# Sixteen floats between the high and the low half of a split operand

## The edit

The low half begins 16 floats (64 bytes) further behind the high half, in `xhl` and in `hidhl`, and the shifts of both halves together take other values for each use. All new shifts are multiples of 32 floats, as before. No instruction is added. The second block's use of `hidhl` and the mixer's use of `xhl` for its output keep the halves without a gap.

```diff
-SHIFT_X = {0: 0, 1: 32, 2: 0, 3: 0, 4: 32, 5: 0}
-SHIFT_HID = {0: 0, 1: 0, 2: 0, 3: 0}
+SHIFT_X = {0: 0, 1: 32, 2: 64, 3: 32, 4: 0, 5: 64}
+GAP = 16
+SHIFT_HID = {0: 0, 1: 64, 2: 32, 3: 0}
...
-        def halves_of(a, first, k):
+        def halves_of(a, first, k, gap=0):
             n = k * SEQ
-            return [a[:, first + i * n:first + (i + 1) * n].rearrange("p (k s) -> p k s", k=k) for i in range(2)]
+            return [a[:, first + i * (n + gap):first + i * (n + gap) + n].rearrange("p (k s) -> p k s", k=k)
+                    for i in range(2)]
...
-        hid_at = {f: halves_of(hidhl, SHIFT_HID[f], 2) for f in SHIFT_HID}
+        hid_at = {f: halves_of(hidhl, SHIFT_HID[f], 2, GAP) for f in SHIFT_HID}
         hidh, hidl = halves_of(hidhl, 0, 2)
-        rows_at = {u: halves_of(xhl, SHIFT_X[u], KD) for u in SHIFT_X}
+        rows_at = {u: halves_of(xhl, SHIFT_X[u], KD, GAP) for u in SHIFT_X}
```

## The program it belongs to

```python
def swiglu(x, w_gate, w_up, w_down):
    return (jax.nn.silu(x @ w_gate) * (x @ w_up)) @ w_down

for i in range(DEPTH):                       # 2
    x = x + 0.5 * swiglu(rms_norm(x, ffn1_norm[i]), ffn1_w_gate[i], ffn1_w_up[i], ffn1_w_down[i])
    h = rms_norm(x, mix_norm[i])
    proj = h @ w_in[i]                       # 1024 x 6160
    ...                                      # SSD mixer, dilated attention, w_out
    x = x + 0.5 * swiglu(rms_norm(x, ffn2_norm[i]), ffn2_w_gate[i], ffn2_w_up[i], ffn2_w_down[i])
```

## Baseline

| | |
|---|---|
| median of 3 runs | 2078.26 us (2073.81 to 2078.41) |
| span of the profiled execution, the only time recorded for it | 2074.6 us |
| TensorE busy | 2039.4 us, 98% |
| weight loads busy | 1891.6 us, 91% |
| VectorE busy | 1695.1 us, 82% |
| ScalarE busy | 1223.3 us, 59% |
| mean HBM traffic | 233 GB/s |

### Its profile

One profiled execution on the slowest core, in us unless ns is written; L12 is line 12 of the kernel. 1 busy time (PEld: TensorE's weight loads), 2 busy tenths in 40 slices (PEclk: granted clock), 3 DMA queues, 4 the chain that ended last, 5 costly groups with the idle time before them and its releaser, 6 DMA issues. The chain is left out here.

```text
span 2074.6 us, 37951 instructions
## 1 busy us (share of the span) xinstructions
PE 2039.4 (98%) x14911; PEld 1891.6 (91%) x14911; DVE 1695.1 (82%) x2106; ACT 1223.3 (59%) x1535; POOL 481.8 (23%) x254
## 2 busy tenths in 40 slices
PE   9999999999999999999999999999999999999997
PEld 9999999999999999999999999999877777777775
DVE  6787868668677887868667767998799999999998
ACT  5335565654334444565654336444478888888886
POOL 4994000007941992000008920000000000000000
PEclk9999999999999999999999999999999999999999
DMA  9775554257765774544257754445669999999994
GB/s 267 270 253 182 164 162 148 97 170 236 253 225 184 257 258 161 177 151 160 82 173 244 262 173 146 129 142 177 240 262 370 370 375 367 372 367 369 368 373 189
DMA packets 239229, 483.74 MB, mean 233 GB/s; under 512 B 10644, under 2 KB 179008, under 8 KB 222752
## 3 DMA queue, kind: packets, MB, share of 16 engines
q1 hardware_dynamic: 227168, 444.11, 61.1%
q0 software_dynamic: 11360, 37.21, 5.4%
q10 hardware_dynamic: 608, 1.12, 0.2%
HBM read 481.31 MB, written 1.09 MB: 233 GB/s over the span
## 5 line engine op out<-in xcount | busy, mean ns | idle before, releaser
L821 PE MATMUL misc<-xhl,ring_low 128*128 128x256 f32 x1568 | 437.3, 279 | 0.0
L820 PE MATMUL misc<-xhl,high_b 128*128 128x256 f32 x1376 | 384.9, 280 | 0.0
L822 PE MATMUL misc<-xhl,high_b 128*128 128x256 f32 x1376 | 383.7, 279 | 0.0
L821 PEld LDWEIGHTS misc<-xhl,ring_low 128*128 128x128 f32 x1568 | 294.7, 188 | 0.8
L3305 DVE TENSOR_TENSOR ring_low<-ring,high_b 128x2048 fp32r<-128x2048 f32 x128 | 287.0, 2283 | 0.6 <-issue 0.6
L2566 DVE TENSOR_TENSOR ring_low<-ring,high_b 128x2048 fp32r<-128x2048 f32 x92 | 252.2, 2780 | 12.6 <-ACT high_b L1919 12.3
L820 PEld LDWEIGHTS misc<-xhl,high_b 128*128 128x128 f32 x1376 | 259.5, 189 | 0.9
L822 PEld LDWEIGHTS misc<-xhl,high_b 128*128 128x128 f32 x1376 | 260.0, 189 | 0.0
L2279 ACT ACTIVATE high_b<-ring 128x2048 fp32r<-128x2048 f32 x124 | 235.7, 1914 | 34.1 <-DMA ring<-in_w_dram 33.3
L1807 POOL TENSOR_SCALAR arena<-arena,cact 128x1024 f32<-128x1024 f32 x56 | 223.3, 3987 | 5.7 <-DMA arena<-in_w_ada_dram 2.4
L1951 ACT ACTIVATE misc<-arena 128x256 f32<-128x256 f32 x66 | 25.7, 389 | 309.4 <-DVE arena L2618 309.4
(11 more groups left out here) (494 smaller groups left out, 5559.1 us busy)
## 6 DMA issues: line engine op xcount, KB each, us to landing
ring<-in_w_dram SPq DMA_DIRECT2D x128, 1024.0 KB, 7.7
ring<-in_w_in_dram SPq DMA_DIRECT2D x72, 1024.0 KB, 5.4
ring_d<-in_w_dram SPq DMA_DIRECT2D x128, 512.0 KB, 4.9
ring<-in_ffn_w_gate_dram SPq DMA_DIRECT2D x44, 1024.0 KB, 5.4
ring<-in_ffn_w_up_dram SPq DMA_DIRECT2D x44, 1024.0 KB, 9.0
ring_d<-in_ffn_w_down_dram SPq DMA_DIRECT2D x88, 512.0 KB, 7.0
arena<-in_w_ada_dram POOLq DMA_DIRECT2D x48, 512.0 KB, 4.9
ring<-in_w_out_dram SPq DMA_DIRECT2D x20, 1024.0 KB, 4.9
```

The lines of the kernel that those rows point to most:

```text
L820: pe.matmul(dst, wh, ml, start=start, stop=False, **kw)
L821: pe.matmul(dst, wl, mh, start=False, stop=False, **kw)
L822: return pe.matmul(dst, wh, mh, start=False, stop=stop, **kw)
```

## On the chip

The edit cost 0.84% of the run time.

The median is 2092.87 us against 2076.03 us before (four runs each); the ratio is 1.0084, 95% interval 1.0063 to 1.0106. Slower was forecast with 0.20; faster, at 2064 us, with 0.60. The span of the profiled execution went from 2074.6 to 2091.4 us, that is 16.8 us.

What follows compares the result with a forecast made beforehand. TensorE, busy 98% of the span, was taken to bound the kernel. 5000 slow products times 4.3 ns is 21 us, which would give 2057; two thirds of it, 14 us, gave 2064 us, range 2046 to 2089.

Steps and rivals of the forecast that it cites:

- TensorE sets the time: Whole kernel: TensorE is busy 98% of the span, and the change touches its operands.
- it runs at one of two paces at the same addresses and clock: Products with x's rows and the gated product: 112 against 116 ns each, at granted clock 1.00.
- A wait knocks the pace over, and it then stays: Same products: one short wait for a split weight, at 515.68 and 771.91 us, lies between the two paces.
- a phase between the moving stream and the weight load: Same products: the pace is a phase between the moving stream and the weight load behind it.
- One product of three at an even distance lets the fast phase come back: Triples, all odd before: one even product lets about 5000 slow products of some 8100 gain 4.3 ns each, 21 us at most.
- The gain of 14 us: Slow products: two thirds of 21 us, as part stays slow and 512-wide products gain less; faster had chance 0.60.
- The other side: Fast stretches: the even product collides every turn, slowing 3000 products by 4.3 ns, 13 us, hence 2091; slower had chance 0.20.

## Review

### Why the prediction was wrong

A triple here is the three products of one split pair of operands, and a distance is the one between the moving operand and the stationary one, in units of 64 bytes, odd or even.

The main cause: the gap of 64 bytes puts one product of each triple at another distance from its weights than the other two, and at an even one, and in no trace did such a triple take the fast time of 340 ns. Before, 912 triples ran at 340 ns; after, none did. With the gap alone the kernel took 2092.09 us (ratio 1.0065 to before), with the new shifts alone 2079.59 us (ratio 1.0003), and with a gap of 512 bytes, which leaves the three distances odd and alike up to whole multiples of 512 bytes, 2075.6 us (ratio 1.0005) with 1355 of 1788 feed-forward triples at 340 ns.

- *TensorE sets the time, and it runs at one of two paces at the same addresses and clock.* Right. The prediction read 112 and 116 to 118 ns from counts; the starts give 113.3 and 117.8 ns. Nearly all that was lost was lost here: the triples took 15.8 us more in all, and the span grew by 16.8 us.

- *A wait knocks the pace over, and it then stays.* Right in kind; a short pause can also turn it back. In the timeline of the kernel before (start, us, instruction), a product starts 180 ns after the one ahead of it, with no wait shown, instead of 118, and the fast pace begins:

```profile
689.35 0.28 PE L822 MATMUL misc<-xhl,high_b 128*128 128x256 f32 x1
...
689.70 0.28 PE L822 MATMUL misc<-xhl,high_b 128*128 128x256 f32 x1
689.82 0.34 PE L820 MATMUL acc<-hidhl,high_r 128*128 128x256 f32 x1
690.00 0.29 PE L821 MATMUL acc<-hidhl,ring_d_low 128*128 128x256 f32 x1
...
690.58 0.28 PE L820 MATMUL acc<-hidhl,high_r 128*128 128x256 f32 x1
...
690.92 0.28 PE L820 MATMUL acc<-hidhl,high_r 128*128 128x256 f32 x1
```

  Three products take 0.35 us ahead of the pause and 0.34 us behind it: 353 ns became 340. After the change the same pause does not bring the fast pace (timeline of the kernel after, the same products, 5.4 us later):

```profile
694.71 0.28 PE L824 MATMUL misc<-xhl,high_b 128*128 128x256 f32 x1
...
695.06 0.28 PE L824 MATMUL misc<-xhl,high_b 128*128 128x256 f32 x1
695.18 0.34 PE L822 MATMUL acc<-hidhl,high_r 128*128 128x256 f32 x1
695.36 0.28 PE L823 MATMUL acc<-hidhl,ring_d_low 128*128 128x256 f32 x1
...
695.95 0.28 PE L822 MATMUL acc<-hidhl,high_r 128*128 128x256 f32 x1
...
696.30 0.28 PE L822 MATMUL acc<-hidhl,high_r 128*128 128x256 f32 x1
```

  0.35 us on both sides. This reads as a draw: a pause sets the pace anew, and the addresses decide whether the fast one is among those that can come. That the pace is a phase between the moving stream and the weight load, as the prediction has it, no run shows; it stays an explanation.

- *One product of three at an even distance lets the fast phase come back.* This is the step that failed, and it was never read from a row: the rows showed that the pace can flip at fixed addresses, not which addresses allow the fast pace. The runs showed the contrary. With the gap alone and the old shifts, one even product of three, no triple was fast and the kernel took 2092.09 us. With all three products at an even distance nearly every feed-forward product took 120.0 ns and the kernel 2103.64 us, so the even distance frees nothing. With a gap of 128 bytes, all odd but unlike, the feed-forward stages had no fast triple either, and stood at 353.4 ns. The gain of 14 us counted on turning two thirds of the slow triples; none turned.

- *The other side: the even product pulls the fast stretches to the slow pace, 13 us, 2091 us.* This happened, with the right size: 912 lost triples times 13.3 ns are 12.1 us. Another 4.7 us came on top, which this side had at nothing. Of these, 3.6 us lie in the first block, where the second and fourth feed-forward stages fell below the old slow pace, to 357.8 and 357.3 ns a triple; 1.1 us came behind it, and no run shows why. That 2091 lies so near to 2092.87 is partly luck, since it was counted from 2078 us, and the kernel before has a median of 2076.03 with the fourth run. Which of the slower paces a stage takes is not fixed by the addresses either: with the gap and the old shifts x's rows have the same addresses in all four feed-forward stages, and the first stood at 353.3 ns a triple, the other three at 357.3 to 357.8. What the prediction lacked was a reason to prefer one side; its chances of 0.60 and 0.20 rested on the step above alone.

### What to carry to other kernels

Where TensorE is busy throughout and its step varies at one clock, count the products in windows of 20 us, and look for two paces before looking for waits. The addresses of the moving and the stationary operand can then be worth a per cent: here the kernels with all products of a triple at like, odd distances between moving and stationary operand (in units of 64 bytes) were the fast ones, and with all three at even distances the kernel was the slowest, 1.2% over the kernel before. A layout should be tried by a run that moves one thing, and judged by the share of fast triples in the trace, since the time also holds the luck of the draw.

### What the runs showed of the hardware

A 256-column product of split operands, behind its own weight load, started every 113.3, 117.8 or 120.0 ns on average over a triple, at a granted clock of 1.00 and with the same instructions. With like, odd distances both 113.3 and 117.8 ns occur at the same addresses; with a mixture of odd and even, each feed-forward stage held one step between 117.8 and 120.0 ns; with all three even, it was 120.0 in the feed-forward stages.

No run moved the weights, which begin at even units of 64 bytes, so the runs alone do not part the distance between the operands from the address of the moving one. The traces speak for the distance. In the mixer's output product the moving operands (the halves of its result y) stand at odd, like addresses throughout, but for 96 of its triples the high half of the weights lies in `in_z`, at an odd unit (1483), so that two of the three distances are even, and for 128 it lies in `ring_d_low`, at an even unit, with all three odd. In each of the eight traces none of the 96 was fast, and 70 to 72 of the 128 were. In the timeline of the kernel before, three products take 0.36 us with the one and 0.34 us with the other:

```profile
385.76 0.28 PE L822 MATMUL acc<-xhl,in_z 128*128 128x256 f32 x1
...
386.12 0.28 PE L822 MATMUL acc<-xhl,in_z 128*128 128x256 f32 x1
...
388.13 0.28 PE L822 MATMUL acc<-xhl,ring_d_low 128*128 128x256 f32 x1
...
388.47 0.28 PE L822 MATMUL acc<-xhl,ring_d_low 128*128 128x256 f32 x1
```

The Trainium skill, "TensorE: Matmul & The Clock Gate", section "Step-by-step: what each phase is for", says that loading the next tile's weights does not take SBUF read bandwidth from the running matmul. No run here parts the two reads; but the step grew by up to 6% (113.3 to 120.0 ns) when the moving operand was shifted by 64 bytes, so here the measurement decides: the relation of the two addresses matters. The same page of the Trainium skill, section "Back-to-back issue gap", gives 262 cycles for the isolated gap of a matmul of 256 columns at the full clock; the fastest step here, 113.3 ns at a granted clock of 1.00 (2.4 GHz), is 272.

The rest is less settled. Like distances matter for the moving operand: no feed-forward triple was fast with the low half 128 bytes off, and 1355 of 1788 were with 512 bytes. For the stationary operand they do not: with the low half of x's rows 128 bytes off, 434 of the mixers' 512 triples that have them stationary were fast (waits counted in). A gap of 256 bytes was not tried, so how far apart counts as alike is open, as is which two reads collide.

The spread of the times may follow the draw, which was not shown, as one run of each kernel was traced. Before, the runs ranged from 2066.18 to 2085.32 us; with all distances even, where only one pace was seen in the feed-forward stages, four runs lay between 2103.4 and 2104.56 us. But with the gap alone, where no triple of the first block was at 340 ns in the trace outside the output product, four runs still ranged from 2090.85 to 2097.2 us.
